# Norm fused into the projection stage, and gate products between the sample index steps

### What does this kernel compute?

```
h = rmsnorm(x, g_pre_mix)
q, k, v, q_idx, k_idx, w_idx, u, g_att, g_ssm = jnp.split(h @ w_in, points, axis=-1)
y_att = attend(q, k, v, q_idx, w_idx, k_idx)        # indexer scores, top k, 8-head softmax attention
y_ssm, s_re, s_im = ssm_branch(u, ...)              # diagonal state space, then gelu(y)*sigmoid(gelu(y) @ w_glu + b_glu)
merged = jax.nn.sigmoid(g_att) * (y_att @ w_att_out) + jax.nn.sigmoid(g_ssm) * (y_ssm @ w_ssm_out)
x = x + rmsnorm(merged @ w_o, g_post_mix)
f, conv_new = conv_ffn(rmsnorm(x, g_pre_ffn), conv_prev, w_up, conv_w, conv_b, w_down)
x = x + rmsnorm(f, g_post_ffn)
```

### What does the change do?

The norm stage is gone as a stage of its own: its loads, squares, roots and transposes are part of the mix stage. The input rows lie in buffers that the stage uses later (`masks`, `rel`, `tok`, `kiT2`). TensorE turns four row tiles, then begins units 0 and 1, third by third in turn; the other five tiles are turned between their products. The first two weight loads are issued among the row loads. The prompt scores now start at unit 5 and come every two steps, where they started at unit 4 and came every three.

In the late stage a gate product follows each of the first five index steps, VectorE and ScalarE work is put in another order, a dummy `Exp` comes ahead of the real one, and the page numbers of the late values are read earlier. The merge weights of units 0 and 1 are loaded and rounded in the late stage; in the merge VectorE makes the low part of unit 0.

```
 # phase_norm removed; phase_mix:
+        thirds_of = [(p % 2, p // 2) for p in range(6)] + [(v, c) for v in range(2, NU) for c in range(3)]
+        place_of = {vc: p for p, vc in enumerate(thirds_of)}
...
+        x_at = [carve(maskf, i * D, D) for i in range(4)] + [carve(relf, i * D, D) for i in range(2)] + \
+               [carve(tokf, i * D, D) for i in range(2)] + [carve(g.kiT2[:, :], 0, D, rows=slice(0, NS))]
...
-            s, off = divmod((v - 4) * 3 * KD + step - 8, 3)
+            s, off = divmod((v - 5) * 3 * KD + step - 8, 2)
 # SyncE
+            load_x(0)
+            load_x(1)
+            load_w(0)
+            load_x(2)
+            load_w(1)
 # ScalarE
+            def start():
+                act.wait_ge(ss_zero, 1)
+                squares(0)
+                root(0)
+                squares(1)
+                x_high(0)
+                high(0)
+                x_high(1)
+                squares(2)
+                x_high(2)
+                x_high(3)
+                high(1)
+                x_high(4)
+            rows_after = {(0, 0): 5, (1, 0): 6, (0, 1): 7, (1, 1): 8}
...
+                if (v, c) == (2, 0):
+                    par.sines(act)
+                if (v, c) in rows_after:
+                    x_high(rows_after[v, c])
 # VectorE: the norm's work (norms, xn, x_low of nine tiles), then
             par.discretise(dve, g)
 # TensorE
+                if v < 2:
+                    pe.wait_ge(h_lo, 3 * c + 3)
...
+            ROWS = {(0, 4): 4, (1, 2): 5, (1, 7): 6, (0, KD + 5): 7, (1, KD + 1): 8}
+            def x_turn(i):
+                n = TILES[i][1]
+                pe.wait_ge(xn_done, i + 1)
+                if i >= 2:
+                    pe.wait_ge(h_lo, i - 1)
+                for k in range(KD):
+                    mm = pe.transpose(h_cols(i)[:, k, :], xn[i % 2][0:n, k * P:(k + 1) * P], g.ident[0:n, 0:n])
+                mm.then_inc(h_turned, 1)
...
+            for i in range(4):
+                x_turn(i)
+            for v, c in thirds_of:
+                third(v, c)
 # phase_late, TensorE
                 pe.matmul(ps[0:NS * JH, 6, 0:SK], qm[:, b, :], kxT[:, b % 2, :], ...).then_inc(sc_done, 1)
+                if b < 5:
+                    glu(b)
...
-            glu(0)
-            glu(1)
-            glu(2)
-            spread_q(2)
-            glu(3)
-            glu(4)
-            spread_q(3)
             glu(5)
...
 # phase_late, VectorE
-            key_dots(0)
+            for b in range(4):
+                key_dots(b)
+            gate(0)
...
             take_largest(rounds // 2)
-            key_dots(1)
+            key_dots(4)
+            gate(1)
             take_largest(rounds - rounds // 2)
...
             dve.tensor_scalar(nmx[:, :], mx[:, :], -1.0, None, ALU.mult).then_inc(nmx_done, 1)
+            gate(3)
 # phase_late, ScalarE
+            for m in range(2):
+                g.mw.high(act, m)
+            act.wait_ge(one_set, 1)
+            act.activation(one[:, :], one[:, :], ACT.Exp)
 # phase_late, SyncE, behind the key pages
+            for m in range(2):
+                g.mw.load(sp, g, m)
 # phase_merge, VectorE
+            dve.wait_ge(w_hi, 1)
+            dve.tensor_tensor(wl[:, 0, :, :], wst[:, 0, :, :], wh[:, 0, :, :].bitcast(F32), ALU.subtract).then_inc(w0_lo, 1)
```

More of the change, by code:

```diff
@@ L82, in newton_rstd @@
     dve.wait_ge(done, base + 5)
[L85 to L191, removed]
@@ L487, in phase_mix, with h_cols @@
         LASTS = 9
+        thirds_of = [(p % 2, p // 2) for p in range(6)] + [(v, c) for v in range(2, NU) for c in range(3)]
+        place_of = {vc: p for p, vc in enumerate(thirds_of)}
         scores = [(i, c, min(BANK, (i + 1) * P - c), h) for i in range(2, NT) for c in range(0, (i + 1) * P, BANK)
                   for h in (0, 2)]
+        maskf = g.masks[:, :]
+        x_at = [carve(maskf, i * D, D) for i in range(4)] + [carve(relf, i * D, D) for i in range(2)] + \
+               [carve(tokf, i * D, D) for i in range(2)] + [carve(g.kiT2[:, :], 0, D, rows=slice(0, NS))]
+        xn = [carve(ringf, i * D, D) for i in range(2)]
+        gain, junk = carve(qTf, 0, D), carve(qTf, D, D)
+        nst = sb("nst", [P, 4, 9])
+        ss, var, std, rstd = (nst[:, i, :] for i in range(4))
+        groups = [(0, 3), (3, 6), (6, 9)]
+        x_in = [sem(f"x_in{i}") for i in range(3)]
+        gain_in, ident_in, ss_zero, ss_done, var_done, std_done, rstd_done, xn_done, h_turned, h_hi, h_lo = (
+            sem(n) for n in ("gain_in", "ident_in", "ss_zero", "ss_done", "var_done", "std_done", "rstd_done", "xn_done",
+                             "h_turned", "h_hi", "h_lo"))
+        def h_cols(i):
+            o = (4 + 2 * (i % 2)) * BANK
+            return psf[:, o:o + KD * P].rearrange("p (k t) -> p k t", k=KD)[:, :, 0:TILES[i][1]]
         w_in = [sem(f"w_in{i}") for i in range(2)]
@@ L597, in bias_store, with load_x @@
                 sp.dma_start(g.d_bias[h, :].rearrange("(p m) -> p m", m=DIST), drow[:, h % 4, :]).then_inc(d_out, 16)
+            def load_x(q):
+                xv = g.x_prompt.rearrange("b (i p) d -> p (b i) d", p=P)
+                for i in range(*groups[q]):
+                    src = xv[:, i, :] if i < NT else g.x_sample.rearrange("b t d -> (b t) d")
+                    sp.dma_start(x_at[i], src).then_inc(x_in[q], 16)
+            sp.dma_start(gain, g.g_pre_mix.partition_broadcast(P)).then_inc(gain_in, 16)
+            sp.dma_start(g.ident[:, :], g.c_ident).then_inc(ident_in, 16)
+            load_x(0)
[3 more added lines that the diff above has]
+            load_w(1)
             sp.dma_start(nci[:, :], g.c_not_causal).then_inc(nci_in, 16)
             for v in range(NU):
-                load_w(v)
+                if v >= 2:
+                    load_w(v)
                 if v == UQ + 1:
@@ L883, in last_copy @@
                 act.activation(x1t[:, :, :].rearrange("p t c -> p (t c)"), ps[:, 5, 0:2 * P], ACT.Copy).then_inc(last_copied, 1)
[L885 to L916, removed]
-                    if (v, c) == (UK, 1):
-                        act.wait_ge(q_turned, 1)
-                        act.activation(u_tok[0:NS, :, :].rearrange("p g c -> p (g c)"), ps[0:NS, 2, :], ACT.Copy).then_inc(q_copied, 1)
-                    evacuate(v, c)
-                    if j == 5 and b + 1 < NBATCH:
-                        y_copy(b)
-                    if c == 0 and v + 1 < NU:
-                        high(v + 1)
-                    if (v, c) == (0, 2):
-                        par.sines(act)
@@ new lines, in squares, with root @@
+            def squares(q):
+                first, last = groups[q]
+                act.wait_ge(x_in[q], 16 * (last - first))
+                for i in range(first, last):
+                    n = TILES[i][1]
+                    if i:
+                        act.wait_ge(ss_done, i)
+                    act.activation(junk[0:n, :], x_at[i], ACT.Square, accum_out=ss[0:n, i:i + 1]).then_inc(ss_done, 1)
+            def root(q):
+                first, last = groups[q]
+                act.wait_ge(var_done, q + 1)
+                act.activation(std[:, first:last], var[:, first:last], ACT.Sqrt).then_inc(std_done, 1)
@@ new lines, in x_high @@
+            def x_high(i):
+                t0, n = TILES[i]
+                if i + 1 < 9:
+                    for q in (1, 2):
+                        if i + 1 == groups[q][0]:
+                            root(q)
+                act.wait_ge(h_turned, i + 1)
+                act.activation(g.hT_h[:, :, t0:t0 + n], h_cols(i), ACT.Copy).then_inc(h_hi, 1)
+            def start():
[11 more added lines that the diff above has]
+                x_high(4)
@@ new lines, in _ @@
+            rows_after = {(0, 0): 5, (1, 0): 6, (0, 1): 7, (1, 1): 8}
+            start()
+            for v, c in thirds_of:
+                for step in range(c * KD, (c + 1) * KD):
+                    if score_at(v, step) is not None:
+                        relu(score_at(v, step))
+                    if step == TURN and turn_of(v) is not None:
+                        tok_copy(turn_of(v))
+                    if bias_at(v, step) is not None:
+                        bias_copy(bias_at(v, step))
+                if (v, c) == (3, 1):
+                    kw_copy()
+                if (v, c) == (6, 2):
+                    b_copy(0)
+                if (v, c) == (7, 0):
+                    u_copy(0)
+                b, j = ssm_at(v, c)
+                if j == 0:
+                    xin_copy(b)
+                    kt_copy(b)
+                if j == 1 and b == 0:
+                    st_copy()
+                if j == 2 and b + 1 < NBATCH:
+                    b_copy(b + 1)
+                if j == 4:
+                    gelu(b)
+                if j == 5 and b + 1 < NBATCH:
+                    u_copy(b + 1)
+                if j == 5 and b + 1 == NBATCH:
+                    y_copy(b)
+                if (v, c) == (UQ, 1):
+                    last_copy()
```

(225 more changed lines are left out.)

14 lines of the change are left out of this document (6 added, 8 removed).

### What does the profiler show before the change?

One profiled execution on the slowest core, in us unless ns is written; L12 is line 12 of the kernel. 1 busy time (PEld: TensorE's weight loads), 2 busy tenths in 40 slices (PEclk: granted clock), 3 DMA queues, 4 the chain that ended last, 5 costly groups with the idle time before them and its releaser, 6 DMA issues.

```text
span 2214.6 us, 33032 instructions
## 1 busy us (share of the span) xinstructions
PE 2061.5 (93%) x12955; PEld 1907.7 (86%) x12955; DVE 1266.7 (57%) x2056; ACT 711.9 (32%) x1045; POOL 547.4 (25%) x428
## 2 busy tenths in 40 slices
PE   2999999999889879799799999999999999999997
PEld 2979889889756549786799999999999999999996
DVE  4788998899376653426344454444544345443455
ACT  4243333322266421134232223222222222322233
POOL 0134343112253221220122222222222222221220
PEclk8999999999899789899899999999999999999998
DMA  3312222332220235332111111111111111111123
GB/s 109 70 51 78 80 82 66 91 114 83 87 69 2 68 114 145 114 129 98 39 48 39 48 49 48 46 42 48 49 49 39 49 48 49 43 44 49 48 86 112
DMA packets 176802, 150.59 MB, mean 68 GB/s; under 512 B 29594, under 2 KB 150842, under 8 KB 176514
## 3 DMA queue, kind: packets, MB, share of 16 engines
q1 hardware_dynamic: 175370, 144.20, 21.4%
q0 software_dynamic: 1280, 4.20, 0.6%
HBM read 119.50 MB, written 27.95 MB: 67 GB/s over the span
## 4 chain that ended last, share of the span: by engine, by line
PE 44%; DVE 4%; issue 2%; DMA 0%; DVEq 0%; SPq 0%
PE ps L58 44%; DVE f_acc L2485 1%; DVE f_acc L2494 1%; DVE g_fT L2517 1%; DVE f_acc L2486 1%; DMA f_x<-d_x 0%; DMA out_y_prompt<-f_x 0%; PE ps L2629 0%; PE ps L2621 0%; DVE f_acc L2525 0%; DVE g_fT L2515 0%; DVE f_x L2570 0%; DVE f_acc L2501 0%; SPq L2347 0%; DVEq L2266 0%
## 5 line engine op out<-in xcount | busy, mean ns | idle before, releaser
L58 PE MATMUL ps<-g_xT_h,f_wh 128*128 128x344 f32 x1536 | 493.0, 321 | 7.5 <-issue 6.6
L58 PE MATMUL ps<-g_xT_l,f_wh 128*128 128x344 f32 x1536 | 491.4, 320 | 0.0
L58 PE MATMUL ps<-g_xT_h,f_wl 128*128 128x344 f32 x1536 | 491.2, 320 | 0.0
L2359 POOL TENSOR_TENSOR f_wl<-f_wst,f_wh 128x1024 fp32r<-128x1024 f32 x94 | 244.9, 2605 | 383.2 <-ACT f_wh L2405 383.2
L58 PEld LDWEIGHTS ps<-g_xT_h,f_wh 128*128 128x128 f32 x1536 | 289.1, 188 | 9.3 <-issue 9.2
L58 PEld LDWEIGHTS ps<-g_xT_h,f_wl 128*128 128x128 f32 x1536 | 289.3, 188 | 0.0
L58 PEld LDWEIGHTS ps<-g_xT_l,f_wh 128*128 128x128 f32 x1536 | 289.2, 188 | 0.0
L1101 PE MATMUL ps<-g_hT_h,j_wh 128*128 128x344 f32 (+1 forms) x840 | 284.9, 339 | 0.3 <-POOL j_wl L675 0.3
L1101 PE MATMUL ps<-g_hT_l,j_wh 128*128 128x344 f32 (+1 forms) x840 | 268.9, 320 | 0.0
L1101 PE MATMUL ps<-g_hT_h,j_wl 128*128 128x344 f32 (+1 forms) x840 | 268.8, 320 | 0.0
L58 PE MATMUL ps<-f_gh,f_wh 128*128 128x344 f32 x768 | 248.8, 324 | 7.6 <-DVE g_fT L2517 6.9
(11 more groups left out here) (419 smaller groups left out, 3364.3 us busy)
## 6 DMA issues: line engine op xcount, KB each, us to landing
f_wst<-in_w_up SPq DMA_DIRECT2D x64, 512.0 KB, 4.0
j_wst<-in_w_in SPq DMA_DIRECT2D x34, 512.0 KB, 4.6
f_wst<-in_w_down SPq DMA_DIRECT2D x32, 512.0 KB, 3.6
d_gates<-j_ring SPq DMA_DIRECT2D x16, 516.0 KB, 3.0
m_gt<-d_gates SPq DMA_DIRECT2D x16, 516.0 KB, 4.7
n_x<-in_x_prompt SPq DMA_DIRECT2D x8, 512.0 KB, 8.0
a_k<-in_cache_k SPq DMA_DIRECT2D x16, 256.0 KB, 2.8
o_wst<-in_w_o SPq DMA_DIRECT2D x8, 512.0 KB, 3.7
```

Of the source, the lines that this page charges most:

```text
L58: mm = pe.matmul(ps[0:m, 3 * slot + c, 0:CH], w[:, k, 0:m], x[:, k, c * CH:(c + 1) * CH], start=(first and k == 0 and n == 0), stop=(last ...
L2359: pool.tensor_tensor(wl[:, s, :], wst[:, s, :], wh[:, s, :].bitcast(F32), ALU.subtract).then_inc(w_lo, 1)
```

### How long did it take before?

| what | value |
|---|---|
| median of 3 executions | 2213.8 us (2213.19 to 2214.97) |
| time of the profiled execution; its span in the trace | 2216.32 us; 2214.6 us |
| TensorE busy | 2061.5 us (93%) |
| VectorE busy | 1266.7 us (57%) |
| ScalarE busy | 711.9 us (32%) |
| GpSimd busy | 547.4 us (25%) |
| norm stage, to the first projection | 0 to 55.06 us |
| first gate product | 768.50 us |

### What happened to the run time?

The kernel needs nearly the same time, 0.23% less.

The changed kernel takes 2210.1 us against 2215.1 us (medians of 20 runs each), a ratio of 0.9977 with a 95% interval of 0.9970 to 0.9984: some 5 us faster, where 27 us were forecast. The profiled execution has a span of 2208.7 us.

What follows compares the result with a forecast made beforehand. The prediction took the kernel to be bound by TensorE where the change acts, but not at its rate. Opening 16, late stage 4 and merge 7 us sum to 27 us, so 2187 us, range 2176 to 2202.

Steps and rivals of the forecast that it cites:

- the opening's gain: Opening: projections can start at 32.6 us instead of 55.06, the two split units end near 62 instead of 78; 16 us.
- a gain of 4 us: Late stage: five of twelve gate products ahead of the index sum, with the Exp table loaded early; 4 us gained.
- the window of TensorE at the end of the index steps: Late stage: the sample index steps hold TensorE at a granted clock of 0.50, half of 2.4 GHz.
- the early table: Late stage: the Exp table loaded early, part of the ground for the 4 us.
- five sets of transposes: Opening: transposes of up to 1.97 us each come between the split units' products, some 8 us together.
- the low clock at the start: Opening: some 2 us counted in the split units' time before the change, from 55.06 to about 78 us.
- its condition: Opening: the 16 us hold if VectorE follows; it had 9 us idle in 100:120.
- the 68 products in 10 us: Opening: the rate by which the two split units' 144 products take 21.2 us.
- The merge: Merge: of the 8.5 us wait for the first low weights about 1.5 remain for a VectorE subtraction; 7 us gained.
- The strongest case against: Whole kernel: VectorE gives back the opening and gate products delay the top-k chain; 2220 us, chance of slower 0.04.
- The second condition: Late stage: gate products at the half clock put off the top-k chain by 13 us, against 7 us won in merge.
- the first: Opening, in the case against: VectorE gives back the whole opening.

### Why was the prediction wrong?

**The main cause of the measured outcome.** The late stage got 15.4 us longer, and that ate the opening's gain. With only that stage put back, and all else as changed, the kernel took 2195.0 us instead of 2210.1. The prediction had given the late stage a gain of 4 us, with no sum behind it; this is the step that failed, with its sign.

**Why the late stage got longer.** The prediction reasoned that five gate products moved ahead of the index scores lengthen that part and shorten what follows. The first half is so: VectorE read the scores 39.2 us after its start of the stage, before it was 18.3. The second half is not, or not enough. Behind the scores the stage of before goes at the pace of VectorE's own work, the top-k search, the products with the keys, the logits, 39.2 us long, of which VectorE waited only 5.6. The gate products ran beside it on TensorE; ahead of the scores VectorE has little to do beside them, and in the changed kernel it idled 7.42, 4.28 and 2.31 us there. With the five products moved alone (and ScalarE's and GpSimd's orders fitted to it), in an otherwise restored late stage, the kernel went from 2195.0 to 2207.3 us. In the profiled execution, which at 2214.0 us was above that median, VectorE idled 8.97 and 10.75 us ahead of the scores, and the way behind them took 43.6 us instead of 39.2. The changed kernel also drew key products ahead of the scores, and so its second part did shrink by 9.0 us (VectorE's busy time there fell from 32.40 to 24.47 us), but the scores had come 20.9 us later. The prediction had read the window of TensorE at the end of the index steps, 10.00 of 10 us busy at a granted clock of 0.50, as the bound; the bound behind the scores was VectorE, with 9.46 of 10 us busy between 770 and 780 us.

TensorE's clock took part in it. From scores to maxima its mean granted clock was 0.92 (1.00 is 2.4 GHz) before and with the late stage put back, but 0.76 in the changed kernel, where it waited 4.3 us for the scores and 2.3 us for the selection, and 0.73 with the products moved alone, where it idled 9.0 us and then ran at 0.50. In that last run VectorE's busy time on this way is the same 32.40 us as with the stage put back, so the 4.4 us by which the way is longer are waits, the largest for query spreads of TensorE (3.88 and 5.03 us). No run separates the clock from the order.

**A second cause that the prediction did not have.** GpSimd's subtractions moved to where VectorE's short operations stand. Four copies of 64x8 took 4.80 us instead of 2.32, and a scaling of 64x8 took 2.62 us instead of 0.22; the first of the copies ended at 735.62 us and the scaling at 807.24, and GpSimd's subtractions of 2.33 and 2.37 us at 735.59 and 807.21. With two waits that keep the two engines apart, and nothing else changed, the copies took 2.50 us, the scaling 0.22, and the kernel 2203.7 us, 6.4 us less by medians (4.4 by the ratios to the kernel before). The Trainium skill, in "SBUF — State Buffer", section "Who interferes with whom", states that VectorE's copies and scalings in a two-port mode and GpSimd's operations hold a shared pair of ports in turn, and that "the other **fully blocks**". This case's trace agrees: both of VectorE's operations ended 0.03 us behind GpSimd's, and they took 1.95 instead of 4.25 us (the first copy) and 0.22 instead of 2.62 (the scaling) when GpSimd was held back.

**A small third part.** The weights of the merge were rounded, and the table of Exp loaded, between the last sigmoid and the real Exp: 3.42 us from 800.01 to 803.43, while the maxima were there at 800.9. Exp began 2.5 us after the maxima, where it had been 1.4 before: the load of 1.28 us stayed in the way, behind 1.99 us of rounding. So the early table, on which the prediction's 4 us rested in part, gained nothing here.

**What held.** The opening: forecast 16 us, on the ground that projections can start once four row tiles are turned, with 8 us of transposes in between, and that VectorE had 9 us idle between 100 and 120 us. Its last projection starts 14.7 us earlier, and VectorE's busy time in that window rose from 10.92 to 15.69 us. With the opening alone the kernel took 2202.1 us against 2213.7, 11.6 us less, so the term was 1 to 4 us too large. That the number is so near is in part luck. The two units split by thirds were done 18.6 us earlier, not 16 (the next unit's first product starts at 61.65 us, before at 80.28; the forecast had the units end near 62 and 78): five sets of transposes cost some 0.8 us each, not 1.6, and the low clock at the start, counted for the kernel before alone, cost some 1.5 us after as well (eleven products came 0.29 us apart instead of 0.16). Then 3.9 us were lost up to the last projection. TensorE waited 3.3 us for ScalarE there, which it did not before; VectorE, of which the prediction made its condition, cost no more than before (11.0 us of waits against 11.7). A reading was off as well: the 68 products in 10 us were 60 products and 8 transposes, so that 144 products take longer than 21.2 us, before and after alike. The merge: forecast 7 us; the wait for the first low weights fell from 8.5 to 2.5 us, and leaving the early weights and VectorE's subtraction out cost 7.1 us.

**The other side.** The strongest case against was put as VectorE giving back the opening together with gate products at the half clock that put the search off by 13 us. The second condition came true, and worse: the scores came 20.9 us later after the start of the stage, with the granted clock at 0.50 between 740 and 750 us and at 0.95 in the 10 us behind. It was tied to the first, which did not come true, and so the range of 2176 to 2202 us left out a time of 2210. Taken singly, a late search of 13 us without the 4 us of gain would have given about 2204 by the same sum (2213.8 - 16 - 7 + 13).

**What stays open.** Some 9 of the 15 us are left when GpSimd is kept apart at two places; a third, the scaling of the selection, stayed stretched (1.47 us, 0.28 before). The place of the gate products accounts for 4.3 us (2.9 by the ratios) when it is undone in a kernel with the search ahead of two key products, and for 12.3 when it is changed alone. Putting the search ahead of those key products made no difference by itself (2209.7 against 2210.1 us), but that order brought a new wait of 5.6 us. With the products put behind the index steps the scores still came 9.1 us later than before: 2.5 us of the stretched copies, a wait of 2.5 us for ScalarE's copies, and two more query spreads of 2.07 us ahead of the scores make that up. A kernel with all of these mended but the stage not put back was not tried.

### What carries over to other kernels?

Before work is moved into a stretch where an engine looks slow or idle, ask which engine's chain bounds the stretch that it leaves: work that ran beside another engine's chain costs little there, and much ahead of the result that this chain waits for (five gate products: some 12 us here). A stage whose two halves are bound by different engines is read in two parts, at the hand-over between them. When GpSimd's element work is moved, look which short copies and scalings of VectorE now stand under it.

### What did the runs show of the hardware?

A copy of 64x8 elements took 2.3 us longer when a GpSimd subtraction of 128x1024 ran behind GpSimd's setup operations (4.25 us against 1.95 without the subtraction; the shortest of the four copies took 0.17). The time lost stands in the trace as the operation's own duration: it looks like slow work of VectorE, not like a wait. So the list of waits names VectorE for TensorE's first wait of the stage, 6.7 us, of which GpSimd's subtraction caused 2.3: with GpSimd kept apart the same wait was 4.4 us.
